# The large experts' last down-projection unit: two transfers of one row on 128 partitions in place of two of 64 partitions

## The edit

The two transfers of the last down unit are cut along the other axis. Before, transfer h filled partitions 64h to 64h+63 with two rows each; after, transfer a fills all 128 partitions with one row each. The place of every row in SBUF, the bytes (two transfers of 512 KB), the number of transfers and the semaphore counts stay as they were.

```diff
                         else:
-                            for h in range(2):
-                                src = exp_w_down[0, bass.ds(e, 1)].rearrange("e (a b) n -> e a b n", a=2)
-                                first = H_COLS * h + H_COLS - 64
-                                src = src[:, :, first:first + 64, :].rearrange("e a b n -> b (e a) n")
-                                sp.dma_start(dst[64 * h:64 * h + 64, :, :], src).then_inc(e_landed[slot], 16)
+                            blocks = exp_w_down[0, bass.ds(e, 1)].rearrange("e (a h b) n -> e a h b n", a=2, h=2)
+                            for a in range(2):
+                                src = blocks[:, a, :, H_COLS - 64:H_COLS, :].rearrange("e h b n -> (e h) b n")
+                                sp.dma_start(dst[:, a, :], src).then_inc(e_landed[slot], 16)
```

## What the kernel has to compute

```python
def swiglu(h, w_gate, w_up, w_down):
    return (jax.nn.silu(h @ w_gate) * (h @ w_up)) @ w_down

def moe_swiglu(h, router_w, w_gate, w_up, w_down):
    logits = (h @ router_w).astype(f32)
    top_val, top_idx = lax.top_k(logits, TOP_K)          # TOP_K = 2
    top_w = jax.nn.softmax(top_val, axis=-1)
    gates = jnp.sum(jax.nn.one_hot(top_idx, N_EXPERTS, dtype=f32) * top_w[..., None], axis=-2)
    y = jnp.zeros_like(h)
    for e in range(N_EXPERTS):
        y = y + gates[..., e:e + 1].astype(h.dtype) * swiglu(h, w_gate[e], w_up[e], w_down[e])
    return y
```

## Where the time went without the edit

| what | value |
|---|---|
| median time, 3 runs | 1090.97 us (1089.01 to 1093.04) |
| the profiled execution: time, span | 1092.61 us, 1090.5 us |
| PE (TensorE matmul) busy | 1044.9 us, 96% |
| DVE, ACT busy | 296.1 us, 264.0 us |
| mean granted clock | 0.986 |
| moved by DMA | 351.07 MB, mean 322 GB/s |
| chain that ended last | PE 82%, DMA 12%, DVE 3% |
| transfers of down units, large experts and small | 1536 KB: x26, 31.8 us to landing; 1024 KB: x44, 30.6 us; 512 KB: x10, 27.5 us |

### One profiled run, no edit

The page is one execution under the profiler, slowest core; times in us unless marked ns, Lnnn a source line. Parts: engine busy times, 40 slices in busy tenths (PEclk is TensorE's granted clock), DMA queues, the critical chain, the costliest instruction groups (busy, mean ns, idle before and its releaser), DMA issues.

```text
span 1090.5 us, 22341 instructions
## 1 busy us (share of the span) xinstructions
PE 1044.9 (96%) x9946; PEld 671.3 (62%) x9946; DVE 296.1 (27%) x509; ACT 264.0 (24%) x451; POOL 39.9 (4%) x50
## 2 busy tenths in 40 slices
PE   8999999999999999999999999999879999999884
PEld 6887888888788855564344567763224468865221
DVE  5777555554577651100000100100000100010101
ACT  6645544443564331001001001001001000100002
POOL 1200000000002000001000010001000001001000
PEclk9999999999999989999999999999999999999898
DMA  9964556555424459999999999999999999999993
GB/s 348 385 217 154 192 173 259 186 193 193 155 109 177 160 214 384 335 357 397 427 426 427 425 346 426 427 325 427 427 429 426 428 332 425 427 369 379 429 424 137
DMA packets 72468, 351.07 MB, mean 322 GB/s; under 512 B 5438, under 2 KB 30238, under 8 KB 46992
## 3 DMA queue, kind: packets, MB, share of 16 engines
q1 hardware_dynamic: 69872, 341.16, 80.5%
q0 software_dynamic: 2096, 7.82, 1.9%
q10 hardware_dynamic: 400, 0.63, 0.2%
HBM read 346.27 MB, written 6.03 MB: 323 GB/s over the span
## 4 chain that ended last, share of the span: by engine, by line
PE 82%; DMA 12%; DVE 3%; issue 1%; ACT 1%; DVEq 0%; ACTq 0%; SPq 0%
PE psum L1456 79%; DMA ring<-in_exp_w_up 6%; PE psum L1453 3%; DMA ring<-in_exp_w_gate 3%; DMA ring<-in_exp_w_down 3%; DVE w_lo L545 1%; DMA bucket_sb<-const_buckets 1%; DVE prob L1159 1%; DVE xg_lo L1337 0%; DVE aT_lo L1049 0%; DVE x_sb L1062 0%; DVE psums L1151 0%; DVE proj L1192 0%; DVE proj L1109 0%; ACT L894 0%
## 5 line engine op out<-in xcount | busy, mean ns | idle before, releaser
L1456 PE MATMUL psum<-ring,tok_b 128*32 128x320 f32 (+1 forms) x2304 | 174.8, 465 | 2.3 <-DVE tok_b L1299 2.3
L1456 PE MATMUL psum<-w_hi,aT_hi 128*128 128x512 f32 (+1 forms) x400 | 155.0, 390 | 3.1 <-DVE aT_lo L1049 2.9
L545 DVE TENSOR_TENSOR w_lo<-raw,w_hi 128x1024 fp32r<-128x1024 f32 x118 | 145.2, 1238 | 44.8 <-PE psum L1456 43.8
L1456 PEld LDWEIGHTS psum<-ring,tok_b 128*32 128x32 f32 x2304 | 122.4, 111 | 52.7 <-issue 20.9
L1456 PE MATMUL psum<-w_hi,aT_lo 128*128 128x512 f32 (+1 forms) x400 | 152.3, 384 | 0.0
L1456 PE MATMUL psum<-ring,heH 128*32 128x256 f32 x2640 | 147.5, 382 | 1.3 <-issue 1.3
L536 ACT ACTIVATE w_hi<-raw 128x1024 fp32r<-128x1024 f32 x118 | 124.0, 1059 | 87.6 <-PE psum L1456 86.3
L1456 PE MATMUL psum<-ring,tok_s 128*64 128x512 f32 (+1 forms) x576 | 122.5, 578 | 14.2 <-DMA ring<-in_exp_w_up 12.0
L1456 PEld LDWEIGHTS psum<-ring,heH 128*32 128x32 f32 x2640 | 87.5, 111 | 57.8 <-issue 4.6
L1419 DVE SCALAR_TENSOR_TENSOR hidH<-psum,info_e,hidH 128x384 f32<-128x384 f32 (+1 forms) x30 | 17.0, 584 | 368.3 <-PE psum L1456 368.0
L1456 PE MATMUL psum<-ring,tok_a 128*32 128x384 f32 (+1 forms) x1536 | 114.4, 460 | 0.7 <-DMA ring<-in_exp_w_gate 0.6
(11 more groups left out here) (237 smaller groups left out, 646.0 us busy)
## 6 DMA issues: line engine op xcount, KB each, us to landing
ring<-in_exp_w_gate SPq DMA_DIRECT2D x64, 1408.0 KB, 29.6
ring<-in_exp_w_up SPq DMA_DIRECT2D x64, 1408.0 KB, 32.0
ring<-in_exp_w_down SPq DMA_DIRECT2D x44, 1024.0 KB, 30.6
ring<-in_exp_w_down SPq DMA_DIRECT2D x26, 1536.0 KB, 31.8
raw<-in_w_in SPq DMA_DIRECT2D x17, 1024.0 KB, 6.5
raw<-in_ffn_w_gate SPq DMA_DIRECT2D x22, 512.0 KB, 3.7
raw<-in_ffn_w_up SPq DMA_DIRECT2D x22, 512.0 KB, 4.7
raw<-in_ffn_w_down SPq DMA_DIRECT2D x11, 1024.0 KB, 4.8
```

Of the source, the lines that this page charges most:

```text
L545: eng.tensor_tensor(low_slot(p), raw_piece(front_slot(p // 2), p % 2), high_slot(p).bitcast(F32), ALU.subtract).then_inc(lo_vec, 1)
L1456: return pe.matmul(dst, a, b, start=start, stop=stop, skip_group_check=True)
```

## Expected

Transfers bound the expert stage, their engines never resting; 26.6 us of returned transfer time, or about 25 us of TensorE waits saved in small experts, put the gain near 25 us: 1066 us, range 1056 to 1086.

## Measured

The kernel now needs 7.5% more time.

The changed kernel takes 1173.74 us (median of 4 runs, 1172.1 to 1175.08) beside 1092.01 us for the kernel before: ratio 1.0748, 95% interval 1.0713 to 1.0782. The span of the profiled execution is 1169.9 us, 79.4 us longer than before.

What follows compares the result with a forecast made beforehand.

Steps and rivals of the forecast that it cites:

- if the new ones run at 428 GB/s: Last down unit of each large expert: condition that the new transfers reach 428 GB/s, the rate elsewhere in the expert stage.
- gain of 5.3 us in each large expert: Transfer time returned in each large expert's slow windows of 309, 222 and 374 GB/s; 26.6 us for five.
- TensorE would be busy throughout: Inside the large experts none of the gain shows; the small experts, waiting on weights, spend it.
- The cause of the slow stretch: Large experts: the last down unit's transfers slow the rate because only they fill half of the partitions.
- the 33 us: Last down unit's transfers, issued at 863.3 to 954.5 us, land some 33 us later, where the later slow stretches lie.
- second sum for the gain: Small experts: TensorE's waits of 12.0 us for up and 10.0 for down units, plus smaller gate wait, about 25 us.
- The way to a slower kernel: 4 KB rows or scattered source are slow: dips stay, about a microsecond more per large expert, 1096 us; slower: chance 0.06.

## Afterwards

### Why the prediction was wrong

It forecast 1066 us, 25 us less than before; the kernel got 82 us slower.

**The main cause of the measured time.** The new transfers' source view has its two blocks of 64 rows as the outermost dimension, and only two of the 16 transfer engines carry such a transfer. While one runs, the busy share of the engines is 0.14 and the rate 55 GB/s, an eighth of the 428 GB/s around it, and an issue behind it on the SyncE queue is held for up to 26.8 us, so that the 14 other engines get nothing to do. With the same rows, bytes and partitions, but the 64 rows outermost and the two blocks inside, all of it is gone and the kernel takes 1067.4 us; with four blocks outermost it takes 1124.1 us, at a share of 0.27 and 112 GB/s. Three sizes of the outermost source dimension, 2, 4 and 64, give 1173.7, 1124.1 and 1067.4 us, against 1092.0 to 1093.4 for the kernel before. That the engines are two and four is read from the mean share and the rate; the trace does not name single engines.

The Trainium skill states this rule on the page "DMA: Bandwidth & Descriptors", section "Why a DMA increments its semaphore by 16 and not by 1": a transfer is spread over the largest number of engines up to 16 that divides the slowest dimension larger than 1 on both sides. By that rule the runs would have 2, 4 and 16 engines; the measured shares of 0.14, 0.27 and about 1.0 agree.

**The step that failed** is the condition "if the new ones run at 428 GB/s", that is, that the new transfers reach the full rate of the stream, on which the forecast's gain of 5.3 us in each large expert rests. The forecast took it from the destination: 128 partitions, as in the transfers that ran at full rate. The source side, where the diff moves a dimension of 2 to the front, was not looked at. Before the change the outermost dimension was 64 on both sides. In place of 5.3 us returned, the last unit of the large expert at position 2 lost 23.3 us of transfer time, counted against 428 GB/s, where 5.3 had been lost: 18.0 us more.

The five large experts do not all lose the same. One window for each of the other four, at positions 0, 3, 5 and 6 of the eight experts, before the change (window; length; busy time of PE, PEld, DVE, ACT and POOL with the number of instructions; granted clock; DMA share; GB/s):

```profile
444.00:504.00 60.00, 60.00 (x937) 35.55 (x930) 5.93 (x21) 5.05 (x15) 3.06 (x3) 1.00 0.93 340
702.00:732.00 30.00, 29.42 (x560) 20.02 (x562) 2.15 (x12) 3.33 (x11) 0.00 (x0) 1.00 1.02 334
880.00:904.00 24.00, 23.07 (x421) 14.27 (x417) 0.00 (x0) 0.36 (x1) 0.00 (x0) 1.00 1.02 319
968.00:992.00 24.00, 24.00 (x384) 15.48 (x380) 1.02 (x5) 0.55 (x2) 0.00 (x0) 0.93 1.01 307
```

and after it:

```profile
444.00:504.00 60.00, 59.09 (x915) 35.21 (x909) 5.93 (x21) 5.05 (x15) 3.07 (x3) 1.00 0.88 313
732.00:774.00 42.00, 31.69 (x624) 21.19 (x620) 2.53 (x15) 1.70 (x7) 0.00 (x0) 0.91 0.61 192
918.00:966.00 48.00, 30.24 (x524) 17.53 (x528) 0.00 (x0) 0.47 (x2) 0.00 (x0) 0.81 0.63 209
1024.00:1072.00 48.00, 38.56 (x587) 24.05 (x583) 2.22 (x8) 3.09 (x8) 0.00 (x0) 0.88 0.63 218
```

The loss in a window is its length times what the rate lacks of 428 GB/s, divided by 428. Positions 3, 5 and 6 lost 6.6, 6.1 and 6.8 us before and 23.2, 24.6 and 23.6 after, much as position 2 did. Position 0, where the 60 us run below 428 GB/s in the kernel before too, went only from 12.3 to 16.1. Its mean DMA share before was 0.93, against 1.02 or 1.01 in the other three windows, so there the engines had idle time in which a slow transfer costs nothing; this reading of the share was not tested. All five make about 74 us more, beside the 79.4 us by which the span grew.

**How the loss reached the end.** In the span, 79.4 us longer, TensorE's waits on expert weights rose by 72.7 us, from 24.7 to 97.4, most of it for down units (10.0 to 69.2 us). After a long wait it began again at a lower clock: in two windows of 6 us without a matmul, at position 2, the granted clock was 0.50 (1.2 GHz), and 0.59 in the window in which matmuls began again. Most of the waiting stands before the down products of the large experts, inside which the forecast held that TensorE would be busy throughout. The line of these matmuls on the page before the change (busy us and mean ns stand after the first bar, the idle time before them after the second):

```profile
L1456 PE MATMUL psum<-ring,heH 128*32 128x256 f32 x2640 | 147.5, 382 | 1.3 <-issue 1.3
```

and on the page after it:

```profile
L1455 PE MATMUL psum<-ring,heH 128*32 128x256 f32 x2640 | 155.8, 397 | 54.9 <-DMA ring<-in_exp_w_down 54.0
```

The idle time before these 2640 matmuls rose from 1.3 to 54.9 us, and they were busy 8.3 us longer; how much of the 8.3 is the lower clock, and how much is waiting booked as busy, no run tells. The rise of the waits and this term make 81 us, close to the longer span; they were measured apart and need not add up exactly.

**The cause of the slow stretch was named rightly.** Before the change the rate fell in a stretch of a large expert, to 222 GB/s in one window at a DMA share of 1.05, and the forecast held that the old transfers were slow because they filled half of the partitions. With four transfers of 64 partitions and one row each in place of two with two rows each, the stretch stayed (258 and 217 GB/s at a share of 1.0) and the time with it, ratio 1.0021 (0.9993 to 1.0049). On 128 partitions with an outermost dimension of 64 or 128 the stretch was gone. The Trainium skill's page "SBUF — State Buffer", section "Door 1: The DMA port swizzle (why `[64,N]` ≈ `[32,N]`)", says that partitions 0 to 63 reach only 8 of the 16 ports; the bottom of the stretch, 222 GB/s before the change and 217 with the four transfers, near half of 428, agrees with it. One reading on the way was loose: the 33 us that the forecast gave the last unit from issue to landing is the median of all transfers into the ring from 850 to 1060 us. The last units alone have a median of 27.5 us over the span; by either figure the one issued at 863.3 us lands in the slow window from 880 to 904 us.

**The size of the gain came out for a transfer that uses all engines, in part by luck.** The forecast returned 5.3 us in each of five experts, 26.6 us in all. With the 64 rows outermost the kernel gained 26.0 us (1093.44 to 1067.40), ratio 0.9756 (0.9735 to 0.9777), and with consecutive rows 27.2 us (1066.22). But by the windows above only four slow stretches stood out, at positions 2, 3, 5 and 6, of 5.3 to 6.8 us, 24.8 us together. At position 0 nothing came back; with the 64 rows outermost the same 60 us have the same rate as before the change, 340 GB/s:

```profile
444.00:504.00 60.00, 60.00 (x915) 35.02 (x909) 5.94 (x21) 5.04 (x15) 3.06 (x3) 1.00 0.90 340
```

So one expert too many and a stretch taken too short evened out. The forecast had a second sum for the gain, the 25 us that TensorE waited for expert weights before the change; it met the size partly by accident: with the 64 rows outermost 11.7 us of waits on the ring stayed, and TensorE's busy time fell by 10.6 us (1044.9 to 1034.3), so part of the waiting had been booked as busy.

**The way to a slower kernel** was named wrongly. The forecast named slow reading of 4 KB rows from scattered places, at about a microsecond an expert; with the same scattered rows, walked with the 64 rows outermost, the kernel took 1067.4 us, within 0.2% of 128 consecutive rows to a transfer.

**What stays open.** Behind the stretch with two engines at position 2 come 18 us at 268 to 285 GB/s with all engines busy; 6.3 of the 23.3 us were lost there. The old stretch, too, lost 5.3 us, where 1.05 MB at half of 428 GB/s would lose 2.45. No run tells what keeps the rate low there. The four transfers of 64 partitions with one row each were also half as large as the two before; whether that size alone keeps the stretch was not tried. The two runs near 1067 us put rows in places where they meet other hidden columns; a kernel with every row in its place, 128 partitions and all engines was not tried.

### What to carry to other kernels

Read a transfer's source and destination views from the outside in before giving it a rate: on this chip an outermost dimension of 2 or 4 on one side cost 106 and 57 us here against 64, with bytes, rows and partitions unchanged. In the windows of a profile, a rate that falls with the DMA share points to too few engines, and a rate that falls at a share near 1.0 to engines that are all busy but slow. Here transfers to 64 partitions did the second (222 GB/s), but so did the 18 us behind a transfer on two engines (268 to 285 GB/s), where no transfer into the ring filled only 64 partitions; the share alone does not name the reason. A slow transfer in a queue that is issued in order costs more than its own time: 19.4 us for the megabyte at two engines' rate became 23.3 us of lost transfer time.

### What was not expected of the hardware

- A transfer on two engines also stops the queue that issues it, for the transfers behind it as well: the longest issue of the last unit took 21.1 us with two engines, 12.2 with four and 2.8 with the 64 rows outermost, and the longest issue of a gate unit, which no edit touched, 26.8, 19.1 and 4.6 us.
- One row on each of 128 partitions, 4 KB long, from two blocks 2.9 MB apart, interleaved row by row, ran at the rate of consecutive rows: 418 to 429 GB/s in the windows, 1067.4 against 1066.2 us.
